# Laying weights out tile by tile: one load of 4 KB runs for each weight tile

## The diff under test

`kernel()` now arranges every weight in memory tile by tile, in the order in which the plan loads the tiles, so that the bytes of a tile stand together and each partition's part is contiguous. A full tile (1024 elements in a partition) is loaded as 128 runs of 4 KB; a tile of fewer columns keeps one run for each row block. Tiles that were put together from several column ranges, each with a transfer of its own, are now one transfer, and the semaphore that says that a tile has landed counts 16 for it. The buffers, the order of the loads and everything behind them stay as they were.

Before, a w_ada tile of the start had four runs of 1 KB in each partition, a tile of 512 columns two runs of 2 KB, and a w_ada tile of 1024 columns one run of 4 KB.

```diff
-        ld = self.tick(f"landed{slot}", 16 * len(job["src"]))
+        ld = self.tick(f"landed{slot}", 16)
...
+        tile_at = Counter()
...
                     q.wait_all(s["free"])
-                    for (at, n, w, k, c0) in s["src"]:
-                        if w == "w_ada0" and n == 256:
-                            dst = stg[slot][:, :, :].rearrange("p k n -> p (k n)").rearrange("p (k n) -> p k n", k=4)
-                            src = weights[w][k * 128:(k + 4) * 128, c0:c0 + n].rearrange("(k p) n -> p k n", p=128)
-                        elif n <= 512:
-                            dst = stg[slot][:, :, at:at + n]
-                            src = weights[w][k * 128:(k + 2) * 128, c0:c0 + n].rearrange("(k p) n -> p k n", p=128)
-                        else:
-                            dst = stg[slot][:, :, :].rearrange("p k n -> p (k n)")
-                            src = weights[w][k * 128:(k + 1) * 128, c0:c0 + n]
-                        e.dma_start(dst, src).then_inc(SEM[f"landed{slot}"], 16)
+                    w, rows, n = tile_shape(s["src"])
+                    whole = stg[slot][:, :, :].rearrange("p k n -> p (k n)")
+                    if rows * n == 1024:
+                        dst, pat = whole, [[1024, 128], [1, 1024]]
+                    else:
+                        dst, pat = stg[slot][:, :, 0:n], [[rows * n, 128], [n, rows], [1, n]]
+                    src = bass.AP(A[w].tensor, tile_at[w], pat)
+                    tile_at[w] += 128 * rows * n
+                    e.dma_start(dst, src).then_inc(SEM[f"landed{slot}"], 16)
...
+def tile_shape(src):
+    n = sum(x[1] for x in src)
+    w = src[0][2]
+    return w, 4 if w == "w_ada0" and n == 256 else 1 if n == 1024 else 2, n
+
+
+def tiles(inputs):
+    weights = {}
...
+    out = {}
+    for kind, s in Plan().whole().order:
+        if kind == "load":
+            w, rows, n = tile_shape(s["src"])
+            parts = [weights[w][k * 128:(k + rows) * 128, c0:c0 + m].reshape(rows, 128, m) for (at, m, w, k, c0) in s["src"]]
+            out.setdefault(w, []).append(np.concatenate(parts, 2).transpose(1, 0, 2).ravel())
+    return {w: np.concatenate(t) for w, t in out.items()}
```

More of the change, by code:

```diff
@@ L2440, in _ @@
             tensor(e)
+def tile_shape(src):
[4 more added lines that the diff above has]
+    weights = {}
+    for l in range(2):
+        for n in ("w_ada", "w_in", "w_q_b", "w_kv_b", "w_out"):
+            weights[f"{n}{l}"] = np.asarray(inputs[n])[l]
+    for n in ("even_w_in", "even_w_out", "odd_w_in", "odd_w_out"):
+        weights[n] = np.asarray(inputs[f"{n}_2"])[0]
+    out = {}
[5 more added lines that the diff above has]
+    return {w: np.concatenate(t) for w, t in out.items()}
 def constants():
@@ L2482, in constants @@
     return c.astype(np.float32)
[L2485 to L2488, removed]
+_INS = ["x", "c", "positions", "b_ada", "q_norm", "kv_norm", "w_fmix", "ln_g", "ln_b", "rel_bias_2", "even_norm_2",
+        "even_pool_w_2", "even_pool_scale_2", "even_q_gain_2", "even_k_gain_2", "odd_norm_2", "odd_q_gain_2",
+        "odd_k_gain_2", "odd_sinks_2"]
 def kernel(**inputs):
@@ L2502 @@
         args[name] = nc.dram_tensor(f"in_{name}", a.shape, _mybir.dt.from_np(a.dtype), kind="ExternalInput").ap()
+    for name, a in tiles(inputs).items():
+        arrays[f"in_{name}"] = a
+        args[name] = nc.dram_tensor(f"in_{name}", a.shape, _mybir.dt.from_np(a.dtype), kind="ExternalInput").ap()
     k = constants()
```

## What the kernel has to compute

```python
def first_block(x, c, ...):                 # layers 0 and 1
    c_act = silu(c)
    for l in range(2):
        mod = c_act @ w_ada[l] + b_ada[l]   # 2048 x 6144
        shift, scale, gate = split(mod, 3)
        h = layernorm(x) * (1 + scale) + shift
        p = h @ w_in[l]                     # 2048 x 3904
        ...                                 # Fourier mixing; attention with w_q_b, w_kv_b
        x = layernorm(ALPHA * x + gate * (y @ w_out[l]), ln_g[l], ln_b[l])

def second_block(x, ...):                   # layers 2 and 3
    for layer in range(2):
        h = rms_norm(x, norm) @ w_in        # even_w_in, then odd_w_in
        ...                                 # pooling and sparse attention; windowed attention
        x = x + y @ w_out                   # even_w_out, then odd_w_out
```

## The kernel as it stood

| | before |
|---|---|
| time, median of 3 runs | 1621.17 us (1620.74 to 1622.86) |
| profiled execution | 1618.0 us, span 1616.2 us |
| TensorE matmuls busy | 1499.9 us, 93% of the span |
| VectorE busy | 1086.5 us, 67% |
| ScalarE busy | 708.8 us, 44% |
| moved by the DMA engines | 345.04 MB, mean 213 GB/s |
| DMA packets | 198952, of them 76208 under 2 KB |

### One profiled run, no edit

The page is one execution under the profiler, slowest core; times in us unless marked ns, Lnnn a source line. Parts: engine busy times, 40 slices in busy tenths (PEclk is TensorE's granted clock), DMA queues, the critical chain, the costliest instruction groups (busy, mean ns, idle before and its releaser), DMA issues.

```text
span 1616.2 us, 25754 instructions
## 1 busy us (share of the span) xinstructions
PE 1499.9 (93%) x10175; PEld 1333.5 (83%) x10175; DVE 1086.5 (67%) x1890; ACT 708.8 (44%) x1199; POOL 29.7 (2%) x54
## 2 busy tenths in 40 slices
PE   3898999989949999999978999999998999999999
PEld 1676888988849888998857998789987998888987
DVE  3435768889987757666676683785655658887553
ACT  1324234334325444444325444454544546655442
POOL 3000000000000000000000000000000000000000
PEclk9999999999979999999988999999999999999999
DMA  9999887999945766676655655447665554444663
GB/s 326 352 354 332 275 285 253 364 328 336 350 158 169 262 170 199 223 256 199 194 147 149 208 159 165 123 154 210 187 194 166 157 157 118 118 117 120 185 218 105
DMA packets 198952, 345.04 MB, mean 213 GB/s; under 512 B 28876, under 2 KB 76208, under 8 KB 198064
## 3 DMA queue, kind: packets, MB, share of 16 engines
q1 hardware_dynamic: 194416, 327.41, 63.8%
q0 software_dynamic: 4416, 16.00, 2.9%
HBM read 341.16 MB, written 2.20 MB: 212 GB/s over the span
## 4 chain that ended last, share of the span: by engine, by line
PE 70%; DVE 14%; SPq 5%; DMA 4%; ACT 4%; issue 3%; DVEq 0%; ACTq 0%
PE PM L1387 59%; PE PB L1387 7%; SPq L1307 5%; DMA stg<-in_w_in 3%; DVE wlo L2074 2%; ACT whi L1751 1%; DVE X L1976 1%; DVE AC L1976 1%; DVE SM L2309 1%; DVE AR L1976 1%; ACT AR L1751 1%; PE PB L1603 1%; DMA stg<-in_w_out 1%; PE PB L1575 1%; PE PB L1678 1%
## 5 line engine op out<-in xcount | busy, mean ns | idle before, releaser
L2074 DVE TENSOR_TENSOR wlo<-stg,whi 128x1024 fp32r<-128x1024 f32 (+2 forms) x417 | 495.3, 1198 | 328.7 <-ACT whi L1751 327.4
L1751 ACT ACTIVATE whi<-stg 128x1024 fp32r<-128x1024 f32 (+2 forms) x417 | 429.8, 1038 | 441.0 <-PE PM L1387 336.3
L1387 PE MATMUL PM<-Hh,whi 128*128 128x256 f32 x1824 | 528.8, 293 | 17.2 <-DVE wlo L2074 9.1
L1387 PE MATMUL PM<-Hh,wlo 128*128 128x256 f32 x1768 | 497.6, 284 | 0.0
L1387 PE MATMUL PM<-Hl,whi 128*128 128x256 f32 x1824 | 497.4, 284 | 0.0
L1387 PEld LDWEIGHTS PM<-Hh,whi 128*128 128x128 f32 x1824 | 353.0, 194 | 36.2 <-issue 18.5
L1387 PEld LDWEIGHTS PM<-Hl,whi 128*128 128x128 f32 x1824 | 342.4, 193 | 0.5
L1387 PEld LDWEIGHTS PM<-Hh,wlo 128*128 128x128 f32 x1768 | 341.3, 193 | 0.0
L1387 PE MATMUL PM<-whi,Hh 128*128 128x512 f32 (+1 forms) x576 | 224.1, 390 | 0.7 <-DVE Hl L2199 0.7
L1387 PE MATMUL PM<-wlo,Hh 128*128 128x512 f32 (+1 forms) x576 | 220.7, 384 | 0.0
L1387 PE MATMUL PM<-whi,Hl 128*128 128x512 f32 (+1 forms) x576 | 218.4, 384 | 0.0
(11 more groups left out here) (270 smaller groups left out, 1477.4 us busy)
## 6 DMA issues: line engine op xcount, KB each, us to landing
stg<-in_w_ada SPq DMA_DIRECT2D x163, 512.0 KB, 6.4
stg<-in_w_in SPq DMA_DIRECT2D x105, 512.0 KB, 5.3
stg<-in_even_w_in SPq DMA_DIRECT2D x80, 512.0 KB, 3.6
stg<-in_odd_w_in SPq DMA_DIRECT2D x72, 512.0 KB, 3.7
stg<-in_w_out SPq DMA_DIRECT2D x64, 512.0 KB, 4.9
stg<-in_even_w_out SPq DMA_DIRECT2D x32, 512.0 KB, 4.2
stg<-in_odd_w_out SPq DMA_DIRECT2D x32, 512.0 KB, 4.5
AR<-in_w_ada SPq DMA_DIRECT2D x29, 512.0 KB, 9.3
```

The source lines that it names most:

```text
L1387: return e.matmul(out, l, r, start=start, stop=stop, skip_group_check=True)
L1751: return e.activation(out, x, f, **k)
L2074: e.tensor_tensor(wlo[s["slot"]][:, :, 0:n], stg[s["slot"]][:, :, 0:n], whi[s["hi"]][:, :, 0:n].bitcast(F32), ALU.subtract).then_inc(SEM[" ...
```

## Measured

The kernel now needs 0.86% less time.

| | before | after |
|---|---|---|
| time, median | 1620.95 us (1620.27 to 1622.86) | 1608.02 us (1604.04 to 1608.69) |
| ratio to before | | 0.9914, 95% interval 0.9901 to 0.9926 |
| profiled execution | 1618.0 us, span 1616.2 us | 1604.04 us, span 1602.2 us |
| TensorE matmuls busy | 1499.9 us | 1496.4 us |
| DMA packets | 198952 | 101416 |

The kernel became 12.9 us faster, almost what was forecast. The bytes are the same, the packets half as many.

The account below looks back on a forecast made before the run. Loads were taken to bound the kernel only at the start, up to 150 us. The fill's 3.6 us and the steps' 9.8 us made 13.4, cut to 12 for hand-overs that may not shrink: 1609 us, range 1599 to 1616.

Parts of the forecast that it names:

- the rest of the kernel: After the start the load queue mostly waits for matmuls to free buffers; counted as nothing, perhaps a microsecond or two.
- The rate: Loads of the start: 4 KB runs would give 405 GB/s for 350, 14% less time per byte.
- The loss that the prediction feared: At the start: contiguous 512 KB blocks read at, say, 320 GB/s, about 11 us longer, 1632 us; chance of slower 0.05.
- The fill: Loading before the first w_in tile lands at 32.3 us: about 26 us becomes about 22.5, a gain of 3.6 us.
- The steps: Seven steps from the first w_in tile to 143.4 us: 15.9 us each falls to about 14.5, gaining 9.8 us.
- TensorE's pace: In the start, TensorE limits a step to 14.5 us (70.51 - 56.03), above the loads' 13.9 us at 405 GB/s.

## Looking back

### Why the prediction was right

It forecast 1609 us; the median was 1608.02 us. The main cause of the gain is that the 64 w_ada tiles of the start are read in runs of 4 KB instead of 1 KB. With 4 KB runs for these tiles and the old run lengths for all other tiles, the kernel took 1607.3 us; with short runs for these tiles as well, 1617.64 us; with short runs for these tiles alone, 1616.26 us, against 1622.2 us for the kernel before in the same series. That the total was met to 1 us is partly luck: the start gave less than the prediction summed for it, and the rest of the kernel, counted as nothing, gave 3 to 4 us.

**The rate: right.** The prediction took 405 GB/s for 350, from a later stretch of the kernel before in which most tiles already had 4 KB runs. Between 20 and 120 us the changed kernel moved 404 GB/s, the one before 353; from 20 to 36 us, when the load queue hardly waits for a buffer, it was 410 against 352.

**Run length or contiguity: it was the runs.** Contiguous tiles with short runs moved 356 GB/s in the start; 4 KB runs that lay 32 KB apart moved 404, and that kernel took 1606.75 us. The loss that the prediction feared, contiguous 512 KB blocks read at some 320 GB/s, did not come.

On this the Trainium skill, in its page "DMA: Bandwidth & Descriptors", section "Specifications", gives 512 B as the smallest transfer for line rate; by that, runs of 1 KB would have been at line rate and the change worth nothing in the start. The trace disagrees: 353 GB/s against 404. The same page of the Trainium skill, in its section "Why small descriptors are slow (HBM only)", names about 3 bus cycles for every packet beside its 32 B beats. An estimate from it is 35/32 cycles a beat at 1 KB and 131/128 at 4 KB, so 7% more rate; the direction agrees, but the measured gain is 14%.

**The fill: right in kind, 3.6 us forecast, 2.3 measured.** The first w_in tile landed at 30.0 us instead of 32.3. The rate settled at about 405 GB/s only from about 20 us on; why not sooner isn't shown (the activations and constants that are loaded first keep their layout).

**The steps: right that TensorE would take over, wrong in where the loads had led and in TensorE's pace.** The start consists of eight steps of eight w_ada and three w_in tiles each. The prediction let the loads lead throughout, with seven steps of 15.9 us behind the first w_in tile, and let TensorE take over at 14.5 us a step, a gain of 9.8 us. TensorE did take over: in the first 150 us the load queue's share of the chain of waits fell to 5.5%, from 49.1% and 24.8% in two profiles of the kernel before. But there the loads held TensorE back only in the last three steps. The first step took 22.5 us (39.17 to 61.71), with VectorE's rotary tables on its path, the next three 13.4 us each, and only the three distances from 101.9 to 148.8 us were 15.4 to 15.8 us. Those three shrank from 46.9 us together to 39.6, by 7.3 us; the steps ahead of them kept their lengths (22.3 and 13.4 us).

TensorE's pace is 13.4 us a step in both kernels. The 14.5 us were the distance between two groups of 44 matmuls, at 56.03 and 70.51 us. Around the first of them the granted clock stood at 0.50, the lower of its two levels (1.2 of 2.4 GHz), from about 54.7 to 58.2 us, after TensorE had stood idle for 3.8 us. That group took 5.68 us and the next one 4.63, which is the whole difference between 14.5 and 13.4.

Two errors cancel here: seven steps of 14.5 us make 101.5 us, and measured were 102.1 us in the changed kernel (36.84 to 138.94), one long step and six short ones. With 13.4 us for TensorE, the prediction's own 13.9 us for the loads of a step would have been the limit; that TensorE nevertheless waits for no load from 30 to 150 us fits loads that run ahead during the long first step. The start as a whole gave 9.85 us at its last step, 2.6 of them already there at the fifth, and 9.4 us at GpSimd's load of ln_g at 267.36 us (276.72 before), where 13.4 were summed and 12 forecast.

**The rest of the kernel: counted as nothing, in truth some 3 to 4 us.** This is what brought the total back to the forecast. The layout with the old run lengths, which leaves the end of the start to the loads, still took 0.9976 (0.9967 to 0.9985) of the time before, and contiguous tiles with the old runs and without merged transfers 0.9982 (0.9973 to 0.9992). So the new layout is worth 1 to 4 us beside the length of its runs. What in it is worth them stays open: not the contiguity of a tile, as far as can be seen, since runs of 4 KB that lay 32 KB apart took 1606.75 us, 0.9908 of the time before, and the contiguous ones 0.9914. That the tiles of a weight lie in the order of their loads, or that each layer's weights are now an input of their own, was not tried apart. Where the time is saved is not settled either. The stage between GpSimd's loads of ln_g (layer 0) and w_fmix (layer 1), in which w_ada and w_in tiles are loaded at up to 420 GB/s, took 202.0 and 202.5 us in two profiles of the kernel before, and 197.9 to 202.7 us in six of kernels with the new layout, with no order by run length: 4 KB runs gave 197.9 and 201.1 contiguous and 201.9 scattered, 2 KB runs 198.9 to 202.7. A single pair of profiles, 202.0 against 197.9, would have made a gain of 4 us of it; the other profiles don't bear that out. Another 0.6 us lies between the last stores' issue and the end, in every kernel with the new layout.

### What to carry to other kernels

Where the chain of waits runs through the load queue, compare its rate with the best stretch of the same trace and ask what runs the tiles there have: 1 KB to 4 KB gave 353 to 404 GB/s, and it is enough to change the tiles of that stage (64 of several hundred made 10.3 of the 13 to 15 us). A chain that runs through the load queue doesn't say that the loads hold the engine back all that time: the queue's share was 49.1% in one profile and 24.8% in another of the same kernel. Look at the distances of the engine's own steps; here three of them were longer than its pace. Before summing a gain, find the next limit in a stretch where the present one does not yet act, and take the pace from equal groups at the same granted clock, not from the first. And don't explain a difference of a few microseconds from one pair of profiles when two executions of one kernel differ by two.

### What was not expected of the hardware

Runs of 2 KB and 4 KB were hard to tell apart, with w_in tiles a quarter of the start's bytes. Where TensorE set the start's pace, 2 KB runs for them gave 401 GB/s and 0.9913 of the time before, 4 KB runs 404 GB/s and 0.9914. Where the loads led its end, 4 KB runs gave 359 GB/s against 356, and 1.4 us at the last step. And 4 KB runs need not stand together to load at the full rate, since 32 KB apart they moved 404 GB/s as well.
